# Expert weights in a ring whose nine slots are taken in turn, and stationary operands without stride

**Profiler page.** How to read it: one execution, slowest core, us unless ns; L and a number is a source line. 1 busy time by engine, 2 the same in 40 slices (tenths; PEclk the granted TensorE clock), 3 DMA queues, 4 the chain that set the end, 5 groups by cost and what they waited for, 6 DMA issues and landing times.

```text
span 2293.4 us, 30673 instructions
## 1 busy us (share of the span) xinstructions
PE 1995.7 (87%) x12518; PEld 1464.3 (64%) x12518; DVE 1048.7 (46%) x1248; ACT 726.8 (32%) x800; POOL 35.0 (2%) x25
## 2 busy tenths in 40 slices
PE   7998777776777777677799999999999999999999
PEld 5775323232332333233488899988888889998887
DVE  5753000000000000000387677877767767787776
ACT  3542000000000000000144447454434444745444
POOL 0100000000000000000000002000000000200000
PEclk8998978888777888888799999999999999999999
DMA  8777899999999999999945655455574565545554
GB/s 322 269 293 315 368 429 429 428 428 429 428 427 430 428 427 429 429 428 427 380 161 169 189 190 184 166 183 185 159 227 173 159 184 192 184 165 184 187 160 131
DMA packets 232936, 658.06 MB, mean 287 GB/s; under 512 B 6356, under 2 KB 121476, under 8 KB 208260
## 3 DMA queue, kind: packets, MB, share of 16 engines
q1 hardware_dynamic: 232836, 656.67, 74.9%
HBM read 655.60 MB, written 1.05 MB: 286 GB/s over the span
## 4 chain that ended last, share of the span: by engine, by line
issue 77%; PE 19%; DVE 1%; POOL 1%; DMA 1%; SPq 0%; ACT 0%; DVEq 0%; POOLq 0%; ACTq 0%
PE psum L1277 3%; PE psum L1278 2%; PE psum L1299 2%; PE psum L1300 2%; PE psum L1301 2%; PE psum L1381 2%; PE psum L1382 1%; PE psum L840 1%; DVE ring_r L2288 1%; PE psum L953 1%; PE psum L954 1%; PE psum L955 1%; SPq L627 0%; DMA work<-in_pool_scale_dram 0%; PE psum L1348 0%
## 5 line engine op out<-in xcount | busy, mean ns | idle before, releaser
L2288 DVE TENSOR_TENSOR ring_r<-ring,ring_r 128x2048 fp32r<-128x2048 f32 (+2 forms) x182 | 452.7, 2518 | 101.7 <-ACT ring_r L1705 100.9
L1277 PE MATMUL psum<-work_r,ring_r 128*128 128x512 f32 x1280 | 450.7, 397 | 4.4 <-DVE ring_r L2288 4.4
L1705 ACT CAST ring_r<-ring 128x2048 fp32r<-128x2048 f32 (+2 forms) x180 | 360.3, 2042 | 284.9 <-PE psum L1382 119.9
L1278 PE MATMUL psum<-work_r,ring_r 128*128 128x256 f32 x1280 | 359.2, 281 | 0.0
L1277 PEld LDWEIGHTS psum<-work_r,ring_r 128*128 128x128 f32 x1280 | 240.2, 188 | 63.4 <-issue 5.5
L1189 PE MATMUL psum<-ring,work 128*32 128x512 f32 x1280 | 186.5, 720 | 101.0 <-DMA ring<-in_w_up_e_dram 101.0
L2269 DVE TENSOR_SCALAR work<-psum,wide_cols,mod 128x32 f32<-128x32 f32 x128 | 33.9, 307 | 522.5 <-PE psum L1169 522.5
L1299 PE MATMUL psum<-work_r,ring_r 128*128 128x256 f32 x928 | 263.3, 284 | 2.5 <-DVE ring_r L2288 2.5
L1300 PE MATMUL psum<-work_r,ring_r 128*128 128x256 f32 x928 | 262.3, 283 | 0.0
L1301 PE MATMUL psum<-work_r,ring_r 128*128 128x256 f32 x928 | 262.0, 282 | 0.0
L1381 PE MATMUL psum<-work_r,ring_r 128*128 128x512 f32 x704 | 246.2, 395 | 2.9 <-DVE ring_r L2288 2.9
(11 more groups left out here) (326 smaller groups left out, 2321.8 us busy)
## 6 DMA issues: line engine op xcount, KB each, us to landing
ring<-in_w_up_e_dram SPq DMA_DIRECT2D x48, 2048.0 KB, 28.2
ring<-in_ffn_w_up_dram SPq DMA_DIRECT2D x41, 2048.0 KB, 7.9
work<-in_w_gate_e_dram SPq DMA_DIRECT2D x32, 2048.0 KB, 11.2
ring<-in_w_gate_e_dram SPq DMA_DIRECT2D x32, 2048.0 KB, 14.2
ring<-in_w_down_e_dram SPq DMA_DIRECT2D x32, 2048.0 KB, 36.9
work<-in_w_down_e_dram SPq DMA_DIRECT2D x32, 2048.0 KB, 34.9
ring<-in_w_in_dram SPq DMA_DIRECT2D x25, 2048.0 KB, 8.1
ring<-in_ffn_w_down_dram SPq DMA_DIRECT2D x32, 1408.0 KB, 7.0
```

Of the source, the lines that this page charges most:

```text
L1277: pe.matmul(dst, w_hi[:, k, cols], h_both(k), start=(k == 0), stop=False)
L1278: mm = pe.matmul(dst[:, 0:S], w_lo[:, k, cols], h_hi_[:, S * k:S * (k + 1)], start=False, stop=(k == KD - 1))
L1705: act.copy(hi_unit(name, unit), raw_unit(name, unit)).then_inc(hi_ready, 1)
L2288: dve.tensor_tensor(lo_unit(name, unit), raw_unit(name, unit), hi_unit(name, unit).bitcast(F32), ALU.subtract).then_inc(lo_ready, 1)
```

**Old kernel.**

- time, median of three: 2298.96 us (2296.39 to 2299.4)
- the profiled execution: time, span: 2295.17 us, 2293.4 us
- busy: TensorE, VectorE, ScalarE, GpSimd: 87%, 46%, 32%, 2%
- read from HBM: 655.60 MB, 286 GB/s over the span
- mean granted TensorE clock: 0.926

**Computes.**

```python
mod = jax.nn.silu(c) @ w_ada[l] + b_ada[l]
shift_m, scale_m, gate_m, shift_f, scale_f, gate_f = [m[:, None, :] for m in jnp.split(mod, 6, axis=-1)]
...
x = x + gate_m * rmsnorm(mixed, g_post_mix[l])
h = rmsnorm(x, g_pre_ffn[l]) * (1.0 + scale_f) + shift_f

def expert_choice_moe(h, w_router, w_gate, w_up, w_down):   # E = 16, cap = 32, width 1024, hidden 2048
    affinity = jax.nn.softmax((h @ w_router).astype(jnp.float32), axis=-1)
    gates, idx = lax.top_k(jnp.swapaxes(affinity, 1, 2), cap)
    ...
    xe = h[b_idx, flat_idx].reshape(B, E, cap, D)
    a = jnp.einsum('becd,edf->becf', xe, w_gate)
    u = jnp.einsum('becd,edf->becf', xe, w_up)
    ye = jnp.einsum('becf,efd->becd', jax.nn.silu(a) * u, w_down)
    ye = ye * gates[..., None].astype(ye.dtype)
    out = jnp.zeros_like(h).at[b_idx, flat_idx].add(ye.reshape(B, E * cap, D).astype(h.dtype))
```

**Change tried.** Two things. First, the tiles: the first expert is written out, and five turns of three experts follow, so that one turn has 36 tiles, which take the nine slots in the same order over and over; before, the order began anew with each expert. The order of the slots, the twelve tiles of an expert and their loads are as before. The four products with zeros that cleared the PSUM accumulators go, since the written-out expert opens them with `start`. Second, x is kept a second time with the features regrouped (`x_wide_`), so that the gathers, the transposes for the router and two of the modulation columns take contiguous 128 columns as their stationary side. The residual add writes it with a strided view, ScalarE copies it back to the natural order (`x_natural`), and the transposes of the natural order wait for that. VectorE lays out the modulation rows 6 to 9 regrouped; the columns of row 7 are computed one product group earlier.

```diff
-        for phase, tiles, turns in (("first", first, 1), ("expert", expert, E), ("layer", layer, LAYERS)):
+        for phase, tiles, turns in (("first", first, 1), ("lead", lead, 1), ("expert", expert, TURNS), ("layer", layer, LAYERS)):
...
+TOGETHER = 3
+TURNS = E // TOGETHER
...
-    names = [(kind, q) for kind in ("gate", "up", "down") for q in range(FB)]
-    return [(name, 1, EXPERT_SLOTS[i % SLOTS]) for i, name in enumerate(names)]
+    names = [(kind, q, j) for j in range(1 + TOGETHER) for kind in ("gate", "up", "down") for q in range(FB)]
+    tiles = [(name, 1, EXPERT_SLOTS[i % SLOTS]) for i, name in enumerate(names)]
+    return tiles[:3 * FB], tiles[3 * FB:]
...
+            expert_weights(0, lead_tiles, None)
+            with sp.Fori(0, TURNS) as turn:
+                for j in range(TOGETHER):
+                    expert_weights(turn * TOGETHER + (j + 1), turn_tiles[3 * FB * j:3 * FB * (j + 1)], turn)
...
                 elif i in (7, 9):
                     for k in range(KD):
-                        mm = pe.matmul(mod_bank(i)[:, k:k + 1], pool_u_[:, 0:D][:, k::KD], first_rows[:],
+                        mm = pe.matmul(mod_bank(i)[:, k:k + 1], pool_u_[:, P * k:P * (k + 1)], first_rows[:],
                                        start=True, stop=True)
...
+            modulation_columns(7)
             win_unit(11)
-            modulation_columns(7)
...
-                    mm = pe.transpose(tokens_turned(t)[:, P * k:P * (k + 1)], x_t[:, t, k::KD], ident[:])
+                    mm = pe.transpose(tokens_turned(t)[:, P * k:P * (k + 1)], x_wide_[:, t, P * k:P * (k + 1)], ident[:])
...
-            chunks_out(0)
-            chunks_out(1)
             for t in range(TT):
                 pe.wait_ge(aff_ready, t + 1)
                 mm = pe.transpose(bank[6][0:E, P * t:P * (t + 1)], aff[:, t, :], ident[:])
             mm.then_inc(affT_done, 1)
-            chunks_out(2)
-            chunks_out(3)
+            pe.wait_ge(x_natural, TT)
+            for b in range(4):
+                chunks_out(b)
...
-            for b in range(4, 8):
-                pe.matmul(bank[b], zeros[:, 0:P], zeros, start=True, stop=True)
...
-                            mm = pe.matmul(bank[2 + q % 2][:, CAP * k:CAP * (k + 1)], x_t[:, t, k::KD],
+                            mm = pe.matmul(bank[2 + q % 2][:, CAP * k:CAP * (k + 1)], x_wide_[:, t, P * k:P * (k + 1)],
                                            scaled_onehot[:, t, bass.ds(e * CAP, CAP)], start=(t == 0), stop=(t == TT - 1))
...
-                                   start=False, stop=True, skip_group_check=True)
+                                   start=(j == 0 and c % 2 == 0), stop=True, skip_group_check=True)
...
+            for t in range(TT):
+                act.copy(x_t[:, t, :].rearrange("p (q k) -> p q k", k=KD),
+                         x_wide_[:, t, :].rearrange("p (k q) -> p q k", k=KD)).then_inc(x_natural, 1)
...
-                    dve.wait_ge(modT_done, {3: 2, 4: 4, 8: 7, 9: 7, 10: 8, 11: 8}.get(i, i - 1))
-                dve.tensor_copy(modrow[i % 2], mod_bank(i).rearrange("p (b n) -> p b n", b=2)).then_inc(modrow_ready, 1)
+                    dve.wait_ge(modT_done, {3: 2, 4: 4, 6: 6, 8: 7, 9: 7, 10: 8, 11: 8}.get(i, i - 1))
+                if 6 <= i < 10:
+                    half = slice(P // 2 * (i % 2), P // 2 * (i % 2 + 1))
+                    dve.tensor_copy(modrow_wide[:, half, :],
+                                    mod_bank(i).rearrange("p (q k) -> p q k", k=KD)).then_inc(modrow_ready, 1)
...
-                dve.scalar_tensor_tensor(out=x_t[:, t, :], in0=gated, scalar=rstd, in1=x_t[:, t, :], op0=ALU.mult,
+                dve.scalar_tensor_tensor(out=x_wide_[:, t, :].rearrange("p (k q) -> p q k", k=KD),
+                                         in0=gated.rearrange("p (q k) -> p q k", k=KD), scalar=rstd,
+                                         in1=x_t[:, t, :].rearrange("p (q k) -> p q k", k=KD), op0=ALU.mult,
                                          op1=ALU.add).then_inc(x_added, 1)
```

More of the change, by code:

```diff
@@ L58, with __init__ @@
 class Ring:
-    def __init__(self, first, expert, layer):
+    def __init__(self, first, lead, expert, layer):
         self.at = {}
@@ L112 @@
 LAYER_SLOTS = (0, 2, 1, 3)
+TOGETHER = 3
+TURNS = E // TOGETHER
+assert TURNS * TOGETHER + 1 == E
 def expert_tiles():
-    names = [(kind, q) for kind in ("gate", "up", "down") for q in range(FB)]
-    return [(name, 1, EXPERT_SLOTS[i % SLOTS]) for i, name in enumerate(names)]
+    names = [(kind, q, j) for j in range(1 + TOGETHER) for kind in ("gate", "up", "down") for q in range(FB)]
+    tiles = [(name, 1, EXPERT_SLOTS[i % SLOTS]) for i, name in enumerate(names)]
+    return tiles[:3 * FB], tiles[3 * FB:]
 def layer_tiles():
@@ L281, in without_units @@
         return [(name, dmas, slot) for name, dmas, _, slot in tiles]
-    ring_plan = Ring(without_units(first_tiles()), expert_tiles(), without_units(layer_tiles()))
+    lead_tiles, turn_tiles = expert_tiles()
+    ring_plan = Ring(without_units(first_tiles()), lead_tiles, turn_tiles, without_units(layer_tiles()))
     first_splits, splits, last_group = Splits(first_tiles()), Splits(layer_tiles(), "small"), last_groups()
@@ L310, in block_kernel @@
         pool_mix = sb("pool_mix", [P, POOLS, S])
-        fixed = sb("fixed", [P, 320])
+        fixed = sb("fixed", [P, P // 2])
         norms = sb("norms", [P, 14])
@@ L354, in block_kernel @@
         mixed_gain = pool_mix[:].rearrange("p c t -> p (c t)")
-        h_flat = h.rearrange("p c t -> p (c t)")
+        x_wide_ = h.rearrange("p c t -> p (c t)").rearrange("p (t d) -> p t d", t=TT)
         rows_in = gn_.rearrange("p (n r) -> p n r", r=P)
@@ L377, in block_kernel @@
         pool_u_ = pool_u[:].rearrange("p g t -> p (g t)")
+        modrow_wide = pool_u_[:, 0:D].rearrange("p (k q) -> p q k", k=KD)
         modrow = [pool_u_[:, 512 * b:512 * (b + 1)].rearrange("p (b n) -> p b n", b=2) for b in range(2)]
@@ L399, in block_kernel @@
         xT = xT_.rearrange("p (c t) -> p c t", c=KD)
-        junk = work[:, sum(sizes[:6]):sum(sizes[:6]) + D]
+        gated = work[:, sum(sizes[:6]):sum(sizes[:6]) + D]
         onehot = onehot_.rearrange("p (t n) -> p t n", t=TT)
@@ L407, in block_kernel @@
         y_part = yp_
-        zeros = fixed[:, 0:256].bitcast(BF16)
         (u_, sa_, _) = carve((FK * S, 4 * 512, FK * S))
@@ L455, in block_kernel @@
         spread = yp_[0:E, 0:256].bitcast(BF16).rearrange("p (e c) -> p e c", e=E)
-        ones_e = fixed[0:E, 256:256 + P // 2].bitcast(BF16)
+        ones_e = fixed[0:E, :].bitcast(BF16)
         out_tok = work[:, 0:2048].rearrange("p (t d) -> p t d", t=TT)
@@ L495, in block_kernel @@
         router_loaded = sem("router_loaded")
-        consts_ready, rel_ready = sem("consts_ready"), sem("rel_ready")
+        consts_ready = sem("consts_ready")
         colsT_done, cols_ready, layer_colsT_done = sem("colsT_done"), sem("cols_ready"), sem("layer_colsT_done")
@@ L517, in block_kernel @@
             sem("att_pT_ready"), sem("att_done"))
-        mixed_taken, squares_done = sem("mixed_taken"), sem("squares_done")
+        mixed_taken, squares_done, x_natural = sem("mixed_taken"), sem("squares_done"), sem("x_natural")
         gain_rows_loaded, mixed_gain_ready, mixed_done = (
@@ L664, in _, with expert_weights @@
                     sp.dma_start(gain_rows[:, 1, :], a["g_post_mix"].to_broadcast([P, D])).then_inc(gain_rows_loaded, 16)
-            with sp.Fori(0, E) as e:
+            def expert_weights(e, tiles, turn):
                 gate = a["w_gate_e"][0][bass.ds(e, 1)].rearrange("a (p k) n -> p (a k) n", p=P)
@@ L670, in _ @@
                 down = a["w_down_e"][0][bass.ds(e, 1)].rearrange("a (q p b) n -> p (a q) b n", p=P, q=FB)
-                for name, _, _ in expert_tiles():
-                    kind, q = name
+                for name, _, _ in tiles:
+                    kind, q, _ = name
                     if kind == "down":
-                        load(name, slot_view(name, 4, D), down[:, q], e)
+                        load(name, slot_view(name, 4, D), down[:, q], turn)
                     else:
                         w = gate if kind == "gate" else up
-                        load(name, slot_view(name, 2, FF), w[:, 2 * q:2 * q + 2, :], e)
+                        load(name, slot_view(name, 2, FF), w[:, 2 * q:2 * q + 2, :], turn)
+            expert_weights(0, lead_tiles, None)
+            with sp.Fori(0, TURNS) as turn:
+                for j in range(TOGETHER):
+                    expert_weights(turn * TOGETHER + (j + 1), turn_tiles[3 * FB * j:3 * FB * (j + 1)], turn)
             held = [None] * SPLIT_SLOTS
@@ L760, in _ @@
             pool.iota(reli.bitcast(I32).rearrange("p (t f) -> p t f", t=TT), pattern=[[-P, TT], [1, S]], base=0,
-                      channel_multiplier=-1).then_inc(rel_ready, 1)
+                      channel_multiplier=-1).then_inc(consts_ready, 1)
```

(65 more changed lines are left out.)

**Forecast.** DMA was taken to bound the experts' stage, with TensorE busy 96.75 of 100 us ahead of it. Sum: 2298.96 - 7.5 - 3.5 - 1 + 0.5 = 2287.5 us, range 2280 to 2295.

**Effect.** Run time stayed within half a per cent, down by 0.38%.

| | before | after |
|---|---|---|
| time, median of five | 2296.43 us (2291.38 to 2299.4) | 2287.93 us (2285.4 to 2291.06) |
| ratio after to before, with 95% interval | | 0.9962 (0.9949 to 0.9975) |
| the profiled execution: time, span | 2295.17 us, 2293.4 us | 2291.06 us, 2289.3 us |
| busy: TensorE, ScalarE | 87%, 32% | 85%, 30% |
| mean granted TensorE clock | 0.926 | 0.919 |

The kernel is faster by 8.5 us of the medians, 0.38%, and the interval of the ratio lies clear of 1. The profiled execution of after is the slowest of its five, so the two spans differ by 4.1 us only; where single moments of the traces are compared, this has to be kept in mind.

What follows compares the result with a forecast made beforehand.

Steps and rivals of the forecast that it cites:

- The stop: Expert weight stream, 230 to 240 us: it stops once; with 36 tiles over nine slots it runs through, -7.5 us.
- Faster gathers inside the stage: Experts' stage, where the DMA engines are the bound: faster gathers bring nothing by themselves.
- The modulation columns: Ahead of the experts' stage, TensorE busy: 32 weight loads become contiguous, -4.6 us at most, -3.5 taken.
- The first gathers: First two gathers: 16 weight loads lose their stride of 8, about -1 us.
- the routing: Routing chain: strided write of x, two ScalarE copies and later chunks added, four zeroing products gone, +0.5 us.
- The level: The time of the kernel before from which the forecast sum starts: 2298.96 us.
- The strongest way to a slower kernel: Routing chain over 8 us longer, modulation columns wait for VectorE, later start eats earlier issue: about 2302 us; slower 0.04.
- Behind the experts: The part of the kernel after the experts' stage: nothing changes.

**Why the prediction was right, and where its sum was not.**

The forecast was 2287.5 us, in a range of 2280 to 2295, and faster. Measured were 2287.93 us and 8.5 us less than before. The main cause is the order of the slots: the weight stream of the experts, which bounds their stage at 429 GB/s, no longer stops behind the first expert. Before, the second expert's first tile had to wait for the slot of the first expert's second down tile; with 36 tiles over the nine slots in turn it waits for that of the fourth gate tile, which is used earlier. With the rewritten loop and the slots begun anew with each expert the kernel took 2298.90 us, with the same loop and the slots in turn 2292.29: 6.6 us. The changed kernel with nothing but the slots begun anew with each expert took 2294.58 us against 2287.93: 6.65 us.

- **The stop, forecast -7.5 us: right.** It was read from one window (DMA share 0.25 from 230 to 240 us) and from an issue at 238.12 us that waited for the tile of the second down product. After, the issue comes at 220.90 and the share is 1.02. From the first load behind a used tile to the last expert tile the stream takes 900.6 us in place of 907.5: 6.9 us. In the three other kernels with the slots in turn it takes 900.9, 902.1 and 902.2 us, in the two with the rewritten loop and the slots anew 909.6 and 908.4, so that with equal loops the traces give 7.5 us. The times give 6.6.
- **Faster gathers inside the stage, forecast nothing: right.** From 300 to 400 us TensorE is busy 66.10 us in place of 74.66, and the stream moves 428 GB/s in place of 429.
- **The modulation columns, whose weight loads lose their stride of 8, forecast -3.5 us: right, a little small.** With the slots in turn and the contiguous columns (those of row 7 one product group earlier) the kernel took 2288.00 us, with the slots in turn alone 2292.29: 4.3 us. The bound of 4.6 us had been worked out from the mean durations of 32 loads, 334 and 191 ns, which count the overlap of neighbouring loads twice; the busy time of these loads fell from 7.8 to 3.7 us, by 4.1. Other engines' chains took nearly nothing of it: in the changed kernel TensorE stays busy for 19.1 of the 20 us from 130 to 150 us and all of those from 150 to 170.
- **The first gathers, forecast -1 us for contiguous weight loads, and the routing, forecast +0.5 us for a strided write of a second copy of x and its copies back: mis-sized.** Together they should have given 0.5 us. In the three profiled kernels with the second copy of x and without the four zeroing products the stretch from the first residual add to the first load behind a used tile takes 32.51, 33.09 and 33.10 us, in the four without it 30.15, 29.63, 31.66 and 29.63: on average 2.6 us more. Four things were missed or taken too small. The strided add takes 2.08 us and not 1.28. The copies back take 1.87 us each. The clock falls earlier, behind TensorE's wait for the add: 24 records of router products took 5.14 us in all three, 2.75 in three of the four others (4.91 in the fourth, so it can fall without the copy as well, and that the wait is the cause is not shown). And the first 16 loads of the gathers run at the lower level, where contiguous ones come every 218 ns (3.49 us for 16) and strided ones every 243 ns (3.89 us): 0.4 us saved, not 1.
- **The loop form (the first expert written out, then five turns of three experts in place of sixteen turns), forecast nothing: missed.** It stood in the sum with no term. Alone it costs 2.4 us (2298.90 against 2296.50), with an interval from 1.4 to 6.9 us. A part of it, 1.3 to 1.5 us, lies between the issue of the second expert's first load and the use of that expert's fifth tile, in the two kernels whose stream stops there. The rest is not located; in the three profiled kernels with the rewritten loop and strided modulation columns the first residual add comes 1.3 to 2.4 us later than in the one execution of the kernel before.
- **The level.** The forecast took 11.5 us off a median of 2298.96 from three runs. With five runs that median is 2296.43, and the gain is 8.5 us. The start was 2.5 us too high and the gain 3.0 us too large. These nearly cancel, so that the forecast time is closer to the measured one (0.4 us) than its sum deserves: that closeness is luck.

By the medians the steps are +2.4 us for the loop form, -6.6 for the slots, -4.3 for the columns, about 0 for the second copy of x, together -8.5. They are differences along one chain of kernels, so that they add up by construction and their sum is no check of them; each median comes from 5 to 29 runs whose times spread over 6 to 11 us.

The strongest way to a slower kernel that had been named, the routing longer by over 8 us, was the right place to look and three times too large: the traces show 2.6 us.

Behind the experts nothing changed, as forecast, but a single execution does not show it: from the copy of the last expert's result to the end of the span the seven profiled kernels, with the same code there, take 1167.1 to 1172.4 us.

**What to carry to other kernels.**

Where transfers are the bound, ask of every slot of a ring how many loads lie between two uses of it. A list of tiles that is not a multiple of the slots and begins anew each turn reuses its first slots early (here after 3 of 9), and this costs nothing in the steady state and 6.6 us at the first turn, where the prefetched tiles are used faster than new ones arrive. Remove a stride from a stationary side where TensorE is the bound, and not where it waits for transfers; here a copy of the data made for it on a chain of small steps brought no gain in time, and in the traces it took 2.6 us where the first loads gave back 0.4. To value one part of a change that also rewrites the loop, build the partner with the new loop and the old rule.

**What the runs showed of the hardware.**

The stride in a weight load costs least where the clock is low. Weight loads of the gathers in the changed kernel:

```profile
206.40 3.49 PEld L1178 LDWEIGHTS psum<-work 128*128 128x128 f32 x16 [2.13 <-DVE work L2281]
213.05 0.97 PEld L1178 LDWEIGHTS psum<-work 128*128 128x128 f32 x8 [1.19 <-issue]
```

and in the kernel with the slots in turn alone, with stride 8 (32 bytes) at a granted clock of 0.50:

```profile
210.26 3.89 PEld L1182 LDWEIGHTS psum<-work,x 128*128 128x128 f32 x16 [0.71 <-DVE work L2278]
```

and in the kernel before, with stride 8 at a granted clock of 1.00:

```profile
256.84 1.98 PEld L1169 LDWEIGHTS psum<-work,x 128*128 128x128 f32 x8 [0.84 <-issue]
```

Contiguous loads come every 218 ns at a granted clock of 0.50 and every 121 ns at 1.00; strided ones every 243 ns at 0.50. At 1.00 the strided ones come every 248 ns. So the strided loads kept nearly the same pace at both levels, and against the contiguous ones they lose 127 ns each at the upper level and 25 at the lower.

The add on VectorE that writes its f32 output with a step of 128 elements (512 bytes; its two inputs are read contiguously) took 2.08 us for 128x1024, the plain one 1.28. The Trainium skill, "SBUF — State Buffer", section "Door 1: The DMA port swizzle", states that SBUF has lines of 16 bytes and that each access which crosses to a new line pays a penalty. Every step of 32 or 512 bytes here is such a crossing, and the weight loads and this add agree with it in kind: the add is slower by a factor of 1.6, the weight loads by 2.0 at the upper level of TensorE's clock and by 1.1 at the lower.

Counted from the issue of the load that ended the stop, both kernels with the rewritten loop and the slots begun anew used the fifth tile 1.3 to 1.5 us later than the kernel with the old loop. Why was not tested. Nor was it tested why all six profiled kernels with the rewritten loop are 1.0 to 2.0 us later at the first block's load near 100 us (100.73 to 101.74, against 99.74), where their work is that of before; with one profiled execution of the kernel before this may be chance.
